# The first two column groups of a feed-forward part as plain 512-token matmuls instead of a 7-product scheme

### What is the reference?

```python
D_MODEL, SEQ = 2048, 512
D_FF = ((8 * D_MODEL // 3 + 255) // 256) * 256          # 5632
...
h2 = rms_norm(x, norm2_w[l]) * (1.0 + scale2) + shift2
g, u = jnp.split(h2 @ w_ffn_in[l], 2, axis=-1)          # [512, 2048] @ [2048, 11264]
x = x + gate2 * ((jax.nn.silu(g) * u) @ w_ffn_out[l])
```

### What does the change do?

The first two groups (16 units, `part` 0) use no 7-product scheme. They are ordered side by side: for each slice pair s, the unit of group 0 and then that of group 1, each group with four PSUM banks of its own. A plain unit takes 24 matmuls of 256 columns (slice k = 0) and 12 of 512 columns (slice k = 1). Both groups read each h2 pair's plain blocks; the four differences are still made for the later groups, behind the plain blocks, and their weights need no sums. Where h2 block 0, which `mov` does not hold, is needed, two new small tiles `q12` hold it. From group 2 on all is as before.

```diff
+PG = 2
+V0 = PG * PAIRS
 def ffn_units():
     table = []
-    for g in range(FG):
+    for s in range(PAIRS):
+        for g in range(PG):
+            table.append((0, g, s, PAIRS, s, None, g))
+    for g in range(PG, FG):
         for s in range(PAIRS):
             table.append((1, g, s, PAIRS, s, None, g))
...
+        PLAIN_BANKS = (((0, 5), (1, 6)), ((4, 3), (2, 7)))
...
 # TensorE
             def bank_free(idx, g):
-                if idx in (0, 4):
-                    pe.wait_ge(ev_act, 2 * (g - 1) + (1 if idx == 0 else 2))
+                e = g - PG - 1
+                if e < 0:
+                    pe.wait_ge((sg_done, sg_done, u_mul, u_mul, sg_done, sg_done, u_mul)[idx],
+                               (1, 2, 1, 2, 3, 4, 3)[idx])
+                elif idx in (0, 4):
+                    pe.wait_ge(ev_act, 2 * e + (1 if idx == 0 else 2))
...
+            def plain_unit(v, g, s):
+                lo_tok, hi_tok = slice(0, HB), slice(HB, 2 * HB)
+                q12h, q12l = q12[s % 2][:, 0:HB], q12[s % 2][:, HB:2 * HB]
+                later = [m.rearrange("p (b n) -> p b n", n=HB)[:, 0:3:2, :] for m in (mov_hi(s), mov_lo(s))]
+                for k in range(2):
+                    for part in range(2):
+                        for t in range(2):
+                            b = bank[PLAIN_BANKS[g][1 - part][t]]
+                            cols = slice((2 * k + part) * HB + t * P, (2 * k + part) * HB + (t + 1) * P)
+                            wh, wl = slot_hi(v)[:, cols], slot_lo(v)[:, cols]
+                            if k == 0:
+                                for n, (xh, xl) in enumerate(((q12h, q12l), (blk(mov_hi(s), 1), blk(mov_lo(s), 1)))):
+                                    dst = b[:, (lo_tok, hi_tok)[n]]
+                                    # three matmuls of 256 columns: wh*xh, wh*xl, wl*xh
...
+                            else:
+                                # three matmuls of 512 columns into b[:]: wh*later[0], wh*later[1], wl*later[0]
...
+                mm.then_inc(e_unit, 1)
...
 # ScalarE, main loop
+            high_p(1)
             h2_block(0)
-            high_p(1)
-            high_s(1)
             h2_high(0)
-            h2_block(1)
-            for w in range(NV):
-                if w + 1 < PAIRS:
-                    h2_high(w + 1)
-                if w + 2 < PAIRS:
-                    h2_block(w + 2)
+            for s in range(PAIRS):
+                high_p(2 * s + 2)
+                if s + 1 < PAIRS:
+                    h2_block(s + 1)
+                    h2_high(s + 1)
+                    h2_high_t(s)
+                    high_p(2 * s + 3)
+                else:
+                    high_s(V0)
+                    h2_high_t(s)
+            plain_silu(0)
+            high_p(V0 + 1)
+            u_high(0)
+            high_s(V0 + 1)
+            plain_silu(1)
+            for w in range(V0, NV):
...
 # VectorE, main loop
             h2_scale(0, 0)
             h2_scale(0, 1)
             low_p(1)
-            h2_combine(0)
-            low_s(1)
-            sum_first(2)
             h2_low(0)
-            sum_second(2)
-            sum_third(2)
-            for w in range(NV):
+            for s in range(PAIRS - 1):
+                h2_combine(s)
+                low_p(2 * s + 2)
+                h2_low(s + 1)
+                h2_low_t(s)
+                low_p(2 * s + 3)
+            sum_first(V0)
+            sum_second(V0)
+            sum_third(V0)
+            h2_combine(PAIRS - 1)
+            sum_first(V0 + 1)
+            low_p(V0)
+            sum_second(V0 + 1)
+            low_s(V0)
+            sum_third(V0 + 1)
+            h2_low_t(PAIRS - 1)
+            plain_product(0)
+            dve.wait_ge(u_mul, 2)
+            comb_first(b0, u_comb, 0)
+            sum_first(V0 + 2)
+            comb_second(b0, u_comb, 0)
+            low_p(V0 + 1)
+            comb_third(b0, u_comb, 0)
+            sum_second(V0 + 2)
+            u_low(0)
+            low_s(V0 + 1)
+            sum_third(V0 + 2)
+            plain_product(1)
+            for w in range(V0, NV):
```

More of the change, by code:

```diff
@@ L175, in build_block @@
         ht = at("ht", STORE + 32 * T, 2 * S)
+        q12 = [at("q12_0", STORE + 34 * T, 2 * HB, F32R), at("q12_1", FORGET + 9 * T, 2 * HB, F32R)]
         u_stage = at("u_stage", STORE + 28 * T, 2 * CW, F32R)
@@ L279, in build_block @@
         ev_act, ev_dve = sem("ev_act"), sem("ev_dve")
+        t_ready, h2_hi_t = sem("t_ready"), sem("h2_hi_t")
         sg_done, u_mul, u_comb, u_hi_done, u_ready, u_stored = (
@@ L360, in raw_landed_at @@
         def raw_landed_at(v):
-            return sum(32 if UNITS[n][0] == 1 else 16 for n in range(v % RING, v + 1, RING))
+            return sum(16 if UNITS[n][0] == 2 else 32 for n in range(v % RING, v + 1, RING))
         def blk(t, n, k=1):
@@ L543, in _ @@
                     sp.wait_ge(lo_p, v - RING + 1)
-                    sp.wait_ge(sums_done, 3 * (v - RING + 1))
+                    if v - RING >= V0:
+                        sp.wait_ge(sums_done, 3 * (v - RING - V0 + 1))
                 dst = e_raw_slot(v).rearrange("p (k n) -> p k n", k=2)
-                if part == 1:
+                if part < 2:
                     for half, c0 in enumerate((DFF + g * HB, g * HB)):
@@ L793, in bank_free @@
             def bank_free(idx, g):
-                if idx in (0, 4):
-                    pe.wait_ge(ev_act, 2 * (g - 1) + (1 if idx == 0 else 2))
-                else:
-                    pe.wait_ge(ev_dve, 7 * (g - 1) + (0, 1, 2, 3, 0, 6, 7)[idx])
+                e = g - PG - 1
[4 more added lines that the diff above has]
+                    pe.wait_ge(ev_act, 2 * e + (1 if idx == 0 else 2))
+                else:
+                    pe.wait_ge(ev_dve, 7 * e + (0, 1, 2, 3, 0, 6, 7)[idx])
@@ new lines, in plain_unit @@
+            def plain_unit(v, g, s):
[11 more added lines that the diff above has]
+                                    dst = b[:, (lo_tok, hi_tok)[n]]
+                                    nc.tensor.matmul(dst, lhsT=wh, rhs=xh, start=s == 0 and n == 0, stop=False,
+                                                     skip_group_check=True)
+                                    nc.tensor.matmul(dst, lhsT=wh, rhs=xl, start=False, stop=False,
+                                                     skip_group_check=True)
+                                    nc.tensor.matmul(dst, lhsT=wl, rhs=xh, start=False, stop=False,
+                                                     skip_group_check=True)
+                            else:
+                                last = s == PAIRS - 1
+                                nc.tensor.matmul(b[:], lhsT=wh, rhs=later[0], start=False, stop=False,
+                                                 skip_group_check=True)
+                                nc.tensor.matmul(b[:], lhsT=wh, rhs=later[1], start=False, stop=False,
+                                                 skip_group_check=True)
+                                mm = nc.tensor.matmul(b[:], lhsT=wl, rhs=later[0], start=False, stop=last,
+                                                      skip_group_check=True)
+                mm.then_inc(e_unit, 1)
@@ L811, in _ @@
             for v, (part, g, s, steps, p, ch, n) in enumerate(UNITS):
-                if g == 0:
-                    pe.wait_ge(q_ready, s + 1)
+                if part == 0:
+                    if g == 0:
+                        pe.wait_ge(q_ready, s + 1)
+                    pe.wait_ge(lo_p, v + 1)
+                    plain_unit(v, g, s)
+                    continue
+                if g == PG:
+                    pe.wait_ge(t_ready, s + 1)
                 if part == 2 and n == 0:
@@ L816, in _ @@
                 pe.wait_ge(lo_p, v + 1)
-                pe.wait_ge(lo_s, v + 1)
+                pe.wait_ge(lo_s, v - V0 + 1)
                 for idx, (bk, wb, qb) in enumerate(products):
-                    if s == 0 and g > 0:
+                    if s == 0:
                         bank_free(idx, g)
@@ L1037, in high_p @@
                     act.wait_ge(unit_done, E_R)
-                nc.scalar.activation(blk(slot_hi(v), 0, 3), blk(e_raw_slot(v), 1, 3), ACT.Copy).then_inc(hi_p, 1)
+                if v < V0:
+                    nc.scalar.activation(blk(slot_hi(v), 0, 4), e_raw_slot(v), ACT.Copy).then_inc(hi_p, 1)
+                else:
+                    nc.scalar.activation(blk(slot_hi(v), 0, 3), blk(e_raw_slot(v), 1, 3), ACT.Copy).then_inc(hi_p, 1)
             def high_s(v):
-                act.wait_ge(sums_done, 3 * v + 3)
+                act.wait_ge(sums_done, 3 * (v - V0) + 3)
                 nc.scalar.activation(blk(slot_hi(v), 3, 4), sums(v)[:], ACT.Copy).then_inc(hi_s, 1)
@@ L1052, in project @@
                     high_p(0)
-                    high_s(0)
                 squares(2 * i + 1)
@@ L1069, in h2_block @@
                 if s >= 2:
-                    act.wait_ge(q_ready, s - 1)
```

(101 more changed lines are left out.)

10 lines of the change are left out of this document (1 added, 9 removed).

### Where does the old version spend its time?

The page is one execution under the profiler, slowest core; times in us unless marked ns, Lnnn a source line. Parts: engine busy times, 40 slices in busy tenths (PEclk is TensorE's granted clock), DMA queues, the critical chain, the costliest instruction groups (busy, mean ns, idle before and its releaser), DMA issues.

```text
span 2793.3 us, 45382 instructions
## 1 busy us (share of the span) xinstructions
PE 2641.8 (95%) x17052; PEld 2410.8 (86%) x17052; DVE 2045.2 (73%) x3235; ACT 1040.1 (37%) x1377; POOL 346.4 (12%) x340
## 2 busy tenths in 40 slices
PE   4689999999999999999679999999999999999998
PEld 3567888878888888888579999999999999989998
DVE  7978887843333367755678888888888879878696
ACT  4233333333333322222344444444444434333343
POOL 2633322210000011223000000000000000000000
PEclk9799999999999999999889999999999999999999
DMA  9876666533333277777314444444454477494743
GB/s 318 261 221 192 171 177 180 165 96 98 93 102 98 83 225 225 248 229 233 102 59 160 145 139 159 159 141 150 152 163 129 159 282 253 148 358 149 287 151 120
DMA packets 385415, 487.55 MB, mean 175 GB/s; under 512 B 17028, under 2 KB 338840, under 8 KB 379128
## 3 DMA queue, kind: packets, MB, share of 16 engines
q1 hardware_dynamic: 364344, 354.10, 40.8%
q0 software_dynamic: 15648, 86.91, 9.0%
q10 hardware_dynamic: 5280, 44.57, 4.0%
HBM read 415.78 MB, written 69.73 MB: 174 GB/s over the span
## 4 chain that ended last, share of the span: by engine, by line
PE 83%; DVE 6%; DMA 3%; issue 3%; ACT 2%; POOL 2%; SPq 0%; POOLq 0%; DVEq 0%; ACTq 0%
PE bank L827 14%; PE bank L830 14%; PE bank L829 14%; PE bank L579 12%; PE bank L581 12%; PE bank L580 12%; DMA w_raw<-in_w_ffn_out 3%; PE bank L710 1%; DVE w_slot L1432 1%; DVE ada_acc L1203 1%; DVE w_slot L1437 1%; POOL ada_sum L1612 1%; PE bank L590 1%; DVE mov L1499 1%; PE bank L731 1%
## 5 line engine op out<-in xcount | busy, mean ns | idle before, releaser
L827 PE MATMUL bank<-mov,w_slot 128*128 128x256 f32 x3696 | 1057.7, 286 | 63.4 <-DVE mov L1499 27.5
L829 PE MATMUL bank<-mov,w_slot 128*128 128x256 f32 x3696 | 1054.3, 285 | 0.0
L830 PE MATMUL bank<-mov,w_slot 128*128 128x256 f32 x3696 | 1053.9, 285 | 0.0
L827 PEld LDWEIGHTS bank<-mov,w_slot 128*128 128x128 f32 x3696 | 718.4, 194 | 67.4 <-issue 34.3
L829 PEld LDWEIGHTS bank<-mov,w_slot 128*128 128x128 f32 x3696 | 718.4, 194 | 0.0
L830 PEld LDWEIGHTS bank<-mov,w_slot 128*128 128x128 f32 x3696 | 718.2, 194 | 0.0
L1178 DVE TENSOR_TENSOR w_lo<-w_raw,w_hi 128x1024 fp32r<-128x1024 f32 (+1 forms) x196 | 244.7, 1249 | 387.6 <-ACT w_hi L863 387.1
L579 PE MATMUL bank<-h_hi,w_hi 128*128 128x512 f32 x1296 | 515.3, 398 | 0.0
L581 PE MATMUL bank<-h_hi,w_lo 128*128 128x512 f32 x1296 | 505.5, 390 | 0.0
L580 PE MATMUL bank<-h_lo,w_hi 128*128 128x512 f32 x1296 | 504.6, 389 | 0.0
L1038 ACT ACTIVATE w_slot<-w_raw 128x768 fp32r<-128x768 f32 x264 | 223.1, 845 | 581.9 <-PE bank L830 546.6
(11 more groups left out here) (203 smaller groups left out, 2452.5 us busy)
## 6 DMA issues: line engine op xcount, KB each, us to landing
w_raw<-in_w_ffn_in SPq DMA_DIRECT2D x352, 256.0 KB, 3.1
w_raw<-in_w_ada SPq DMA_DIRECT2D x160, 512.0 KB
w_raw<-in_w_ffn_out SPq DMA_DIRECT2D x88, 512.0 KB, 4.5
u_fm<-u_stage POOLq DMA_DIRECT2D x22, 1792.0 KB, 7.1
mov<-u_fm ACTq DMA_DIRECT2D x22, 1792.0 KB, 10.8
w_raw<-in_w_in SPq DMA_DIRECT2D x132, 256.0 KB
w_raw<-in_w_in SPq DMA_DIRECT2D x64, 512.0 KB
shift_raw<-in_w_ada SPq DMA_DIRECT2D x32, 512.0 KB, 8.0
```

The lines of the kernel that those rows point to most:

```text
L827: nc.tensor.matmul(dst, lhsT=wh, rhs=xh, start=s == 0 and t == 0, stop=False, skip_group_check=True)
L829: nc.tensor.matmul(dst, lhsT=wh, rhs=xl, start=False, stop=False, skip_group_check=True)
L830: mm = nc.tensor.matmul(dst, lhsT=wl, rhs=xh, start=False, stop=last, skip_group_check=True)
```

### How long did it take before?

| | before |
|---|---|
| median of 3 | 2795.8 us (2795.72 to 2797.96) |
| profiled execution | 2794.91 us, span 2793.3 us |
| busy over the span: TensorE, VectorE, ScalarE | 95%, 73%, 37% |
| granted TensorE clock, mean over the span | 0.978 |
| TensorE busy, 1374.0 to 1456.0 us (group 0) | 53.9 of 82.0 us |
| VectorE busy in that stretch | 60.2 us |
| ScalarE busy in that stretch | 35.2 us |
| `mov` low part, 7 blocks, VectorE (L1499) | 2.0 us each |
| weight low part, 3 blocks (L1432), 4 blocks (L1437), VectorE | 0.96 us, 1.22 us |
| weight high part, 3 blocks (L1038), 4 blocks (L1042), ScalarE | 0.85 us, 1.05 us |
| h2 scaling to `ht` (L1470), one of the two per pair, VectorE | 0.68 us |
| h2 differences (L1474, L1480, L1484), VectorE | 0.69, 0.42, 0.42 us |
| h2 scale and shift to blocks, ScalarE, two per pair (L1075) | 0.80 us each |
| DMA over group 0 | 52 GB/s |

### What happened to the run time?

Run time went down by 1.2%.

The changed kernel takes 2762.6 us (median of 4 runs, 2759.3 to 2765.9) against 2796.9 us before (4 runs, 2795.7 to 2799.4): 34.3 us less, a ratio of 0.9875 with a 95% interval of 0.9861 to 0.9889. The prediction said 2765 us and a range of 2759 to 2774.

What follows compares the result with a forecast made beforehand. VectorE and ScalarE, not TensorE, were taken to bound group 0, and TensorE from group 1 on. The sum 121.2 - 90.2 - 3 - 2.5 + 5.6 = 31 us saved gave 2765 us, range 2759 to 2774.

Steps and rivals of the forecast that it cites:

- A plain unit takes 5.64 us, sixteen 90.2: Groups 0 and 1: 24 matmuls at 0.12 us and 12 at 0.23 us per unit, replacing 121.2 us.
- VectorE needs about 7.5 us and ScalarE about 6 us of the pair's 11.3 us: Groups 0 and 1, per h2 pair: both engines' conversions fit behind 11.3 us of matmuls, so TensorE isn't held up.
- The first matmul comes 5.6 us sooner: Start of group 0: less work stands between the reciprocal and the first matmul, so it starts 5.6 us earlier.
- The clock time of 1369 us: Start of group 0: estimated time of the first matmul, behind a reciprocal that ends at 1364.2.
- The low clock at the start costs 3 us: First matmuls of group 0: the granted clock is low after the idle gap, counted as 3 us lost.
- the feared case: Groups 0 and 1: clock stays at half, sixteen units last some 164 us, time about 2835 us; slower given 0.02.
- A stall of 2.5 us in group 2's first unit: Change to group 2: the fifth product waits 2.5 us for group 1's gate bank, whose silu waits for group 0's u.
- All of the gain reaches the end: Everything behind groups 0 and 1: unchanged and TensorE-bound, so all 31 us saved show in the time.
- the two costs: Low clock at the start of group 0, 3 us, and stall at the change to group 2, 2.5 us.
- its account of the bound: Group 0 before: VectorE and ScalarE set the pace, 11.10 us per h2 pair, with TensorE busy for 6.77 us.

### Why was the prediction right?

The main cause of the 34.3 us: in the kernel before, group 0 was not bound by TensorE, but by VectorE and ScalarE making the h2 blocks and the weights' parts in turns: 11.09 us for most of the 8 slice pairs (7.8 us of VectorE's work and 3.3 us of its waiting for ScalarE), for 5.04 us of matmuls at full clock. The change gives TensorE 11.24 us of matmuls per pair and takes work off the two others, and it moves weight conversions ahead in ScalarE's order, so that TensorE never waits there. That is shown: with two thirds of group 0's matmuls left out of the kernel before, the pairs still came every 11.09 us and the kernel took 2797.9 us (one run); and after the change TensorE's waits for the low part of h2, seven of 27.5 us in all, are gone.

Point by point, as the prediction had it:

- **A plain unit takes 5.64 us, sixteen 90.2.** Measured: 5.62 us each (unit starts at 1447.55, 1453.17 and 1458.79 us), so 89.9.
- **VectorE needs about 7.5 us and ScalarE about 6 us of the pair's 11.3 us, so neither holds TensorE up.** Right. From 1374 to 1456 us after the change VectorE was busy 54.96 and ScalarE 40.77 of 82 us, which is 7.5 and 5.6 us in 11.24, and TensorE 82 of 82. (The durations of VectorE's instructions for a pair add up to 7.9 us; the next one starts before the recorded end of the one before.)
- **The first matmul comes 5.6 us sooner.** Measured from the reciprocal, 5.4 us. The clock time of 1369 us missed, as the reciprocal began 3.4 us later in that trace, for reasons ahead of the change.
- **The low clock at the start costs 3 us.** It cost 1.9: 91.8 us from first matmul to group 2, less 89.9. The granted clock was 0.58 in the first 4.9 us and 1.00 from then on, up to group 2, and no gap stood in that stretch. The mean over group 0 in the kernel before was 0.81, with seven gaps of 1.5 to 5.8 us. So the feared case, a clock at half for all sixteen units and some 2835 us, did not come.
- **A stall of 2.5 us in group 2's first unit.** It came where it was forecast, at the fifth product, which needs a bank that ScalarE frees with group 1's silu, and that waits until group 0's u is staged; but it was 0.9 us. Group 0's last unit ended at 1458.79 us, TensorE came to the fifth product 8.65 us later (8.5 predicted) and went on at 1468.32, 9.5 us later, where I had counted 10.8. I had added up the full durations of VectorE's work in between.
- **All of the gain reaches the end.** Right: 35.0 us were saved up to group 2 and 34.3 in the time. What follows was 4.0 us shorter in that trace, but it lay anywhere from 1293 to 1299 us in the traces of five kernels that do the same there but for that stall, and the profiled run of the changed kernel was the fastest of its four.

With the measured sizes the sum is 121.3 - 89.9 - 1.9 - 0.9 + 5.4 = 34.0 us, against 34.3 in the time. The forecast was 31: the two costs were taken 1.1 and 1.6 us too high, and that is nearly all of the difference.

What the prediction didn't see is how much of the gain needed neither plain products nor the groups side by side. It took 11.1 us for the work of the two engines, and this is where its account of the bound was loose. By the trace VectorE was idle for 3.3 us of it, behind ScalarE's queue: the high part of the next weights came after h2's high parts and h2's next blocks. With only those calls put in another order, both groups in turn and all products as before, the kernel took 2772.7 us, 22.7 less. With the two groups side by side, such an order and still 7 products the time was 2764.8 us (both groups summed into one set of banks and one eviction left out), and with plain products and such an order, but the groups in turn, 2766.7 (group 1 read another h2 block in the place of block 0). Up to group 2 the order alone saved 22.4 us; side by side on top of it 8.6 us more, plain products on top of it 7.6 (5.4 of them by the earlier start), and both together 12.6. They don't add up, as TensorE has no wait left in these two groups of the changed kernel that more relief could remove.

Together they bring three things. Side by side leaves slack on VectorE only with plain weights: it was busy 7.5 of 11.24 us, while with the 7-product scheme it needed 11.1 us of each 11.97 and waited for ScalarE in the other 0.9, against 10.08 us of matmuls. The plain start needs 5.4 us less before the first matmul. And a plain group takes four PSUM banks, so that two groups fit into the program's eight, while a group with 7 products takes seven. The price is 16 units at 5.62 instead of 5.04 us, 9.3 us more matmul time; so side by side with 7 products, with 6.7 us of waits and without that price, was some 1.5 us shorter between first matmul and group 2, and lost by its later start.

Not tried: side by side and plain products with the old order on ScalarE, and the better order together with one plain group only.

### What carries over to other kernels?

Where operands are made while the first group of a matmul loop already runs, work out that group's pace by itself: the share over the whole run (TensorE 95% busy) hid seven waits of 27.5 us in one group. Before rewriting the arithmetic of such a stretch, read the two preparing engines in the timeline side by side; if each waits for the other in turn, try their order first, as it cost no arithmetic here and gave 22.7 of 34.3 us. Then give TensorE more work per prepared operand, and test the parts one by one, since parts that remove the same wait don't add up.

### What did the runs show that was not expected?

- ScalarE worked off its instructions strictly in the order given: the weights' high part, ready to run, stood behind 3.0 us of other work (from 1377.75 to 1380.77 us in the kernel before) while VectorE waited. The Trainium skill, PSUM — Partial Sum Buffer, section "Engine vs sequencer instructions", says that the queues of ScalarE and VectorE are strictly first in, first out; the trace agrees.
- At a granted clock of 1.00 (2.4 GHz) a 256-column matmul starts 0.120 us after the one before, and a 512-column one 0.228 us (12 of them in 2.74 us, 1444.81 to 1447.55), so two 256-column matmuls cost 12 ns more than one of 512. The Trainium skill, TensorE: Matmul & The Clock Gate, section "Wait — 56ns, not 53.3ns?", has from start to start the columns over 2.4 GHz, which is 0.107 and 0.213 us, and about 2.5 ns on top when warm. The measured steps are 13 to 15 ns above the columns; the measurement decides, and here, with float32 operands and a weight load for each matmul, the part on top is five to six times that. By that page's figure a plain unit would take 5.2 us, an estimate; it took 5.62. For the cold array the page has columns over 1.2 GHz and nothing on top, which the 0.21 us of the first 256-column matmuls bears out.
- VectorE's instructions follow each other more closely than their durations say: a 512-column one lasts 0.68 us, and the next starts 0.60 us after it did. Over the 16 instructions of a pair with both groups side by side and 7 products the durations add up to 12.3 us, and the engine was busy for 11.1. Who adds durations counts too much; that was a part of my error for that kernel, which I had expected at 2776 us or more and which took 2764.8, and of the stall that was forecast at 2.5 us and was 0.9.
